# The strips of w_ada beside the scan: seven buffers in place of three, issued by ScalarE two blocks ahead

## The chip, the cores and the metric

The kernel runs as one program on the 8 cores of one Trainium2 chip. Each core has five engines with their own instruction streams: TensorE (PE, with weight loads shown as PEld), VectorE (DVE), ScalarE (ACT), GpSimd (POOL) and SyncE (SP, which here only starts transfers). Engines wait for each other by semaphores. Each stream is executed in order, so an instruction that waits holds up all behind it. SP and ACT can both start DMA transfers, each on its own queue. The metric is the device time in microseconds (us) of the slowest core, as a median of runs.

## The reference, cut to what matters

One layer of a streaming encoder is computed for a prompt of 2048 frames and a sample of 32. What matters here:

```
def trunk_layer(x, c, rwkv_prev, rwkv_s0, attend, P, l):
    mod = (jax.nn.silu(c) @ P["w_ada"][l] + P["b_ada"][l])[:, None, :]
    sh1, sc1, g1, sh2, sc2, g2 = jnp.split(mod, 6, axis=-1)
    h = modulate(x, P["norm_mix_g"][l], sh1, sc1)
    proj = h @ P["w_in"][l]
    ...
    y_r, s_new, last_row = rwkv7_branch(p_r, rwkv_prev, rwkv_s0, ...)
    ...
    x = x + g1 * (merged @ P["w_out"][l])
    h2 = modulate(x, P["norm_mlp_g"][l], sh2, sc2)
    x = x + g2 * (jnp.square(jax.nn.relu(h2 @ P["w_ff1"][l])) @ P["w_ff2"][l])
```

`w_ada` has 1024 rows and 6144 columns. Its first third gives `sh1` and `sc1`, which are needed at the start. The other 4096 columns (`g1`, `sh2`, `sc2`, `g2`) are needed only after the scan.

## The kernel before

Each core computes the whole prompt up to its own 256 frames and has its own copy of everything; cores do not exchange data. The stages follow each other: modulation and first norm, the projection by `w_in` for most frames, the scan (`build_rwkv`), the attention, the merge and the MLP.

The scan goes in turns of 128 frames, turns 1 to 16 for the prompt and turn 17 (`LAST`) for the sample. A turn is a chain of small products on TensorE (64 x 64), each of which waits for a copy or a mask that DVE or ACT makes of the product before. From turn 15 on (`OWN_TURN`) the output is computed too; at the end of such a turn TensorE turns the normed output (L1347), which waits for a chain over DVE, ACT (a square, L1543), POOL and DVE.

To fill TensorE's waits, `BesideScan` puts other products between the steps of a turn. They come in blocks, up to four a turn (quarters 0 to 3), numbered g; I call a block by turn and quarter, as (15,2). The first 41 blocks are what is left of the projection by `w_in` (L783). The last 11, from (13,2) to (16,3), are the late columns of the modulation: strips of 128 columns of `w_ada`, 512 KB each, 32 in all, three a block and two in the last (`ada_tiles`). Before the strip's first product TensorE waits for its transfer (`modulation_products`, L808).

The strips go through a ring of three buffers: the two halves of `w2_raw` (in the trace `w_raw`), through which the weights of the projection came, and `proj2_mixed` (in the trace `proj_mixed`). SP starts the transfers in the loop of its turns: after the row load of the turn (L1021) and, in turn 16, the store of the output of turn 15 (L1622), it calls `load_ada` for the block after each of four blocks. Strip a is started when strip a - 3 has been used (`ada_used`). After the last turn SP stores the last projected row as `p_shift` (L1599, 14 x 128 elements of 4 bytes) and the state.

ACT takes a finished block out of PSUM (`take`, `take_modulation`): two copies (L833), then a store of the two rows (L836). It does so at fixed places of its turn: behind the copies `N2` (quarter 0), `yt` (quarter 1; the trace says `wkv_Y`), `Q2` (quarter 2) and behind the last `SA` and `Oa` (quarter 3). The next things it does are, in quarter 1, the copies `Y2` (the trace says `wkv_power_turned`), in quarter 2 the copies `R2` (`wkv_R`), and in quarter 3 of turn 15 the square of the output and then the copies `Vp` and `Kt` of the next turn.

Of the kernel before, what the change touches and what calls it, by code (L numbers as in the profile page):

```python
# [27 lines left out]
P = 128  # L28
D = 1024
KD = D // P  # L30
# [139 lines left out]
class Map:  # L170


    def __init__(self, nc, start, held=None):
        self.nc, self.next, self.held, self.size = nc, start, held, 0

    def take(self, name, shape, dt=F32):
        size = int(np.prod(shape[1:])) * 4
        if self.held and self.next < self.held[1] and self.next + size > self.held[0]:
            self.next = self.held[1]
        t = self.nc.alloc_sbuf_tensor_at(name, list(shape), dt, offset=self.next)  # L180
        self.next += -(-size // 32) * 32
        return t
# [522 lines left out]
class BesideScan:  # L705
# [7 lines left out]
    def __init__(self, ctx, nc, k, room):  # L713
# [9 lines left out]
        self.raw, self.hi = room.take("w2_raw", [P, 2, KD, P]), room.take("w2_hi", [P, 2, KD, P], F32R)  # L723

# [7 lines left out]
        self.ada_loaded, self.ada_used = [sem(f"ada2_loaded{i}") for i in range(3)], sem("ada2_used")  # L732
        self.issued = 0

    def open(self, banks, room):
        self.banks = banks
        self.out, self.mixed_out = (room.take(n, [P, 2, w]) for n, w in (("proj2_out", NKEY // 2), ("proj2_mixed", KD * P // 2)))
        self.ring = [self.raw[:, 0], self.raw[:, 1], self.mixed_out[:, :, :].rearrange("p a b -> p (a b)").rearrange("p (k n) -> p k n", n=P)]

# [74 lines left out]
    def load_ada(self, sp, g):  # L814

        for a in self.ada_tiles(g) if len(self.blocks) <= g < self.nblocks else ():
            if a == 0:
                sp.wait_ge(self.lo_made, len(self.tiles))
                self.wait_mixed_stored(sp)
            if a >= len(self.ring):  # L820
                sp.wait_ge(self.ada_used, a - len(self.ring) + 1)
            sp.dma_start(self.ring[a % len(self.ring)], self.w_ada[:, :, self.ada[a] * P:(self.ada[a] + 1) * P]).then_inc(
                self.ada_loaded[a % len(self.ring)], 16)

    def take_modulation(self, act, g):
# [8 lines left out]
        ins.then_inc(self.taken, 1)  # L834
        act.wait_ge(self.taken, g + 1)
# [8 lines left out]
    def take(self, act, g):  # L844
# [14 lines left out]
        if self.ended(g) is not None:  # L859
            self.make_hi(act, n + 2)  # L860
            self.load(act, n + 3)

# [88 lines left out]
class Rwkv:  # L951
# [39 lines left out]
    def open(self, ctx, nc, room):  # L991
# [11 lines left out]
        self.beside.lo = room.take("w2_lo", [P, 2, KD, P], F32R)  # L1003
        self.state_rows, self.state_rows_in = sb("state_rows", (64, NP * P)), sb("state_rows_in", (64, NP * P))
# [600 lines left out]
def build_rwkv(nc, k):  # L1605


    with ExitStack() as ctx:
# [14 lines left out]
        with nc.Block() as block:  # L1623
            @block.sync
            def _(sp):
                beside.load(sp, 2)
                sp.dma_start(w.state_rows_in[:, :].rearrange("v (h k) -> v h k", k=HD), k.s_in.rearrange("h v k -> v h k")).then_inc(w.state_loaded, 16)
                for turn in turns:
# [9 lines left out]

                    for at in [(turn - 1, 3)] + [(turn, quarter) for quarter in range(3)]:
                        if beside.block(*at) is not None:  # L1640
                            beside.load_ada(sp, beside.block(*at) + 1)
# [854 lines left out]
```

## Time and profile before

| what | value |
|---|---|
| median of 3 runs | 1481.0 us (1479.08 to 1482.42) |
| the profiled execution | 1486.77 us |
| its slowest core, number 4, span | 1485.0 us |
| spans of the cores | 1468.1 to 1485.0 us |
| TensorE busy in the span | 1318.1 us (89%) |
| ACT busy in the span | 513.3 us (35%) |
| w_ada strips beside the scan | 22 through w_raw and 10 through proj_mixed, 512 KB each |
| their median time from issue to landing | 5.1 and 4.3 us |

The profile shows one execution. Its page gives the slowest core; the trace can be asked for every core. A row of the timeline is a run of like instructions of one engine, and where the engine stood idle before it, the row ends with that idle time and what released it. "issue" there means that nothing the profile shows was waited for.

### The profile page before, as it was taken

What the parts mean: (1) busy time and instruction counts of PE and PEld (TensorE: products, weight loads), DVE (VectorE), ACT (ScalarE), POOL (GpSimd) and SP (SyncE); (2) the same over time, 40 slices, a digit from 0 to 9 for tenths busy, and PEclk for the clock granted to TensorE, in tenths of its full rate; (3) what the DMA queues carried; (4) which work ended last, traced back from release to release, by engine and by line L of the source; (5) the groups of instructions that cost most, each with busy time, mean ns of one, the idle gap of its engine ahead of it and who ended that gap; (6) DMA issues with size and microseconds to landing.
All of it is one profiled execution on the core that took longest, in us unless ns stands there. A gap on an engine that the chain in (4) does not pass through costs nothing. (4 is left out here: it accounts for less than half of the span.)

```text
span 1485.0 us, 44310 instructions; the slowest of 8 cores (1468.1 to 1485.0 us)
## 1 busy us (share of the span) xinstructions
PE 1318.1 (89%) x19809; PEld 1194.6 (80%) x19809; DVE 751.8 (51%) x1699; ACT 513.3 (35%) x1144; POOL 323.0 (22%) x295
## 2 busy tenths in 40 slices
PE   4499999989999999999999989986536795999997
PEld 3398899988888898888889878875524695999996
DVE  0374443455654545454554445553546764666564
ACT  1474431223333333333333223322105643444433
POOL 0200001043343434244443223221102201000001
PEclk9699999999999999999999999998676897999998
DMA  8463132122221221122222245322164344455550
GB/s 237 121 201 102 55 110 74 50 58 61 64 75 37 65 61 55 51 66 62 63 74 62 59 118 147 103 75 52 12 174 148 116 138 113 142 164 164 161 166 32
DMA packets 210441, 144.33 MB, mean 97 GB/s; under 512 B 14038, under 2 KB 201796, under 8 KB 210252
## 3 DMA queue, kind: packets, MB, share of 16 engines
q1 hardware_dynamic: 166652, 109.36, 25.8%
q10 hardware_dynamic: 43600, 32.14, 7.4%
q8 instruction: 156, 2.56, 0.8%
q14 instruction: 33, 0.27, 0.1%
HBM read 119.14 MB, written 22.35 MB: 95 GB/s over the span
## 5 line engine op out<-in xcount | busy, mean ns | idle before, releaser
L783 PE MATMUL wkv_front<-h_hi_late,w_hi 128*128 128x400 f32 (+1 forms) x328 | 113.2, 345 | 0.0
L783 PE MATMUL wkv_front<-h_hi_late,w_lo 128*128 128x400 f32 (+1 forms) x328 | 111.0, 338 | 0.0
L783 PE MATMUL wkv_front<-h_lo_late,w_hi 128*128 128x400 f32 (+1 forms) x328 | 110.5, 337 | 0.0
L760 POOL TENSOR_TENSOR w_lo<-w_raw,w_hi 128x1024 fp32r<-128x1024 f32 x33 | 78.9, 2390 | 129.0 <-ACT w_hi L755 120.6
L2317 DVE TENSOR_TENSOR ff_lo<-ff_raw,ff_hi 128x1024 fp32r<-128x1024 f32 x64 | 78.4, 1225 | 42.0 <-ACT ff_hi L2266 42.0
L2027 PE MATMUL ff_ps<-h_hi,ff_hi 128*128 128x288 f32 x256 | 78.2, 305 | 14.0 <-DVE h_lo L2333 14.0
L2266 ACT ACTIVATE ff_hi<-ff_raw 128x1024 fp32r<-128x1024 f32 x64 | 67.5, 1054 | 55.8 <-PE ff_ps L2027 48.9
L1361 DVE TENSOR_TENSOR wkv_one_power<-wkv_x,two_identities 128x256 f32<-128x256 f32 x136 | 56.8, 419 | 50.3 <-PE wkv_x L1219 25.0
L2027 PE MATMUL proj_ps<-h_hi_late,h_hi_early 128*128 128x400 f32 (+1 forms) x216 | 78.4, 363 | 0.0
L2027 PE MATMUL proj_ps<-h_lo_late,h_hi_early 128*128 128x400 f32 (+1 forms) x216 | 77.9, 361 | 0.0
L2027 PE MATMUL proj_ps<-h_hi_late,h_lo_early 128*128 128x400 f32 (+1 forms) x216 | 77.7, 360 | 0.0
L2027 PE MATMUL ff_ps<-hidden_hi,ff_hi 128*128 128x288 f32 x256 | 76.4, 298 | 0.6 <-DVE ff_lo L2317 0.6
L2027 PE MATMUL ff_ps<-h_lo,ff_hi 128*128 128x288 f32 x256 | 76.4, 298 | 0.0
L2027 PE MATMUL ff_ps<-h_hi,ff_lo 128*128 128x288 f32 x256 | 76.2, 298 | 0.0
L2027 PE MATMUL ff_ps<-hidden_lo,ff_hi 128*128 128x288 f32 x256 | 75.5, 295 | 0.0
L2027 PE MATMUL ff_ps<-hidden_hi,ff_lo 128*128 128x288 f32 x256 | 75.4, 294 | 0.0
L1550 POOL TENSOR_TENSOR wkv_sum<-wkv_YT,two_identities 128x256 f32<-128x256 f32 x34 | 29.7, 874 | 204.2 <-DVE wkv_YT L1364 204.1
L783 PEld LDWEIGHTS wkv_front<-h_hi_late,w_hi 128*128 128x128 f32 x328 | 61.5, 188 | 5.2
L783 PEld LDWEIGHTS wkv_front<-h_hi_late,w_lo 128*128 128x128 f32 x328 | 61.6, 188 | 3.9
L547 ACT ACTIVATE rows_room<-proj_ps 128x384 f32<-128x384 f32 (+2 forms) x45 | 23.4, 519 | 119.5 <-PE proj_ps L2027 119.4
L783 PEld LDWEIGHTS wkv_front<-h_lo_late,w_hi 128*128 128x128 f32 x328 | 61.7, 188 | 3.5
L1436 DVE TENSOR_TENSOR state<-wkv_x,state 128x128 f32<-128x128 f32 x66 | 18.9, 286 | 85.5 <-PE wkv_x L1234 85.5
(354 smaller groups left out, 3642.2 us busy)
## 6 DMA issues: line engine op xcount, KB each, us to landing
ff_raw<-in_w_ff SPq DMA_DIRECT2D x64, 512.0 KB, 4.1
w_raw<-in_w_in ACTq DMA_DIRECT2D x30, 512.0 KB, 4.2
w_raw<-in_w_ada SPq DMA_DIRECT2D x22, 512.0 KB, 5.1
ada_w<-in_w_ada SPq DMA_DIRECT2D x8, 1024.0 KB, 15.6
x_rows<-in_x_window SPq DMA_DIRECT2D x16, 512.0 KB, 4.1
rows_mixed<-keep_proj SPq DMA_DIRECT2D x14, 576.0 KB, 4.5
w_raw<-in_w_in SPq DMA_DIRECT2D x12, 512.0 KB, 6.3
proj_mixed<-in_w_ada SPq DMA_DIRECT2D x10, 512.0 KB, 4.3
```

The lines of the kernel that those rows point to most:

```text
L547: act.activation(unmixed[:, g % 2, 0:width], ps[g % 2][:, 0:width], ACT.Copy).then_inc(taken, 1)
L760: pool.tensor_tensor(self.lo[:, n % 2], self.raw[:, n % 2], self.hi[:, n % 2].bitcast(F32), ALU.subtract).then_inc(self.lo_made, 1)
L783: mm = pe.matmul(self.bank(g)[:, 0:w], weights[:, n % 2, kk, :], h[:, kk, :], start=(kk == 0 and j == 0), stop=last)
L1361: op(dve.tensor_tensor(self.mine(out, g), self.slot(self.x[g], s), bcm(k.ii[:, :], 2 * CH), ALU.add), (name, g))
L1436: op(dve.tensor_tensor(S, self.slot_chunk(self.x[g], 0, c), S, ALU.add), ("Sa", c, g))
L1550: o.done(pool.tensor_tensor(self.mine(out, g), self.mine(x, g), bcm(k.ii[:, :], 2 * CH), ALU.add), (name, g), turn)
L2027: mm = pe.matmul(out, w(i), x(kt), start=(first and i == 0 and j == 0), stop=(last and i == n - 1 and j == 2))
L2266: hi_s.done(act.activation(whi[:, u % 2], raw[:, u % NRAW], ACT.Copy), u, 1)
L2317: lo_s.done(dve.tensor_tensor(wlo[:, u % 2], raw[:, u % NRAW], whi[:, u % 2].bitcast(F32), ALU.subtract), u, 1)
```

## The change

The ring gets seven buffers. The four new ones are the two halves of `w2_hi` and the two of `w2_lo`, which held the split weights of the projection and are free once its last block is done; two tensors (`ada2_room0`, `ada2_room1`) are laid over them. `load_ada` moves from SP to ACT: at the end of `take` and inside `take_modulation`, between the copies and the store, ACT starts the strips of the block after next (g + 2). The wait for `ada_used` is gone, since the taking of block g has waited for all strips up to that block, and strip a - 7 is one of them. The number of strips and of products is the same.

```diff
@@ BesideScan.__init__
+        self.strips = [nc.alloc_sbuf_tensor_at("ada2_room0", [P, 2, KD, P], F32, offset=room.where["w2_hi"])]
...
-        self.ada_loaded, self.ada_used = [sem(f"ada2_loaded{i}") for i in range(3)], sem("ada2_used")
+        self.ada_loaded, self.ada_used = [sem(f"ada2_loaded{i}") for i in range(7)], sem("ada2_used")
@@ open
         self.ring = [self.raw[:, 0], self.raw[:, 1], self.mixed_out[:, :, :].rearrange("p a b -> p (a b)").rearrange("p (k n) -> p k n", n=P)]
+        self.ring += [s[:, i] for s in self.strips for i in range(2)]
@@
-    def load_ada(self, sp, g):
+    def load_ada(self, act, g):
 
         for a in self.ada_tiles(g) if len(self.blocks) <= g < self.nblocks else ():
             if a == 0:
-                sp.wait_ge(self.lo_made, len(self.tiles))
-                self.wait_mixed_stored(sp)
-            if a >= len(self.ring):
-                sp.wait_ge(self.ada_used, a - len(self.ring) + 1)
-            sp.dma_start(self.ring[a % len(self.ring)], self.w_ada[:, :, self.ada[a] * P:(self.ada[a] + 1) * P]).then_inc(
+                act.wait_ge(self.lo_made, len(self.tiles))
+                self.wait_mixed_stored(act)
+            act.dma_start(self.ring[a % len(self.ring)], self.w_ada[:, :, self.ada[a] * P:(self.ada[a] + 1) * P]).then_inc(
                 self.ada_loaded[a % len(self.ring)], 16)
@@ take_modulation
         ins.then_inc(self.taken, 1)
+        self.load_ada(act, g + 2)
         act.wait_ge(self.taken, g + 1)
@@ take
             self.load(act, n + 3)
+        self.load_ada(act, g + 2)
@@ build_rwkv, sync
-
-                    for at in [(turn - 1, 3)] + [(turn, quarter) for quarter in range(3)]:
-                        if beside.block(*at) is not None:
-                            beside.load_ada(sp, beside.block(*at) + 1)
```

On SP, in turn 16 and behind it, the queue has stood like this before (`rows_mixed` is the row load of turn 17, `keep_yrT<-wkv_o` the store of an output):

```order
L1021 DMA rows_mixed_49<-keep_proj 128x14x32 [waits front_pool,front_dve,wkv_pe]
L1622 DMA keep_yrT<-wkv_o 128x4x128 [waits wkv_dve]
L822 DMA w_raw<-in_w_ada 128x8x128 [waits ada2_used] x2
L822 DMA proj_mixed<-in_w_ada 128x8x128 [waits ada2_used]
L822 DMA w_raw<-in_w_ada 128x8x128 [waits ada2_used] x2
L822 DMA proj_mixed<-in_w_ada 128x8x128 [waits ada2_used]
L822 DMA w_raw<-in_w_ada 128x8x128 [waits ada2_used] x2
L1599 DMA out_p_shift<-mask_le 128x14x1
L1602 DMA out_p_wkv<-state_rows 64x8x64 [waits state_kept]
```

and with the change, at the same place of SP:

```order
L1025 DMA rows_mixed_49<-keep_proj 128x14x32 [waits front_pool,front_dve,wkv_pe]
L1626 DMA keep_yrT<-wkv_o 128x4x128 [waits wkv_dve]
L1603 DMA out_p_shift<-mask_le 128x14x1
L1606 DMA out_p_wkv<-state_rows 64x8x64 [waits state_kept]
L1626 DMA keep_yrT<-wkv_o 128x4x128 [waits wkv_dve]
```

The strips are gone from between the store of the output of turn 15 and `p_shift`, which waits for nothing of its own.

On ACT, the end of turn 15 (quarter 3 and the start of turn 16) has stood like this before:

```order
L833 ACTIVATE proj_out<-wkv_front 2x3x64 [waits proj2_stored0,ada2_used]
L833 ACTIVATE proj_out<-wkv_front 2x3x64
L836 DMA keep_mod_rows<-proj_out 2x384 [waits proj2_taken]
L1543 ACTIVATE wkv_rhoS<-wkv_o 128x512 [waits wkv_dve]
L1488 ACTIVATE wkv_V<-wkv_y 128x256 [waits wkv_pe]
```

and with the change, at the same place of ACT:

```order
L834 ACTIVATE proj_out<-wkv_front 2x3x64 [waits proj2_stored0,ada2_used]
L834 ACTIVATE proj_out<-wkv_front 2x3x64
L823 DMA ada_room_2998<-in_w_ada 128x8x128
L823 DMA w_raw<-in_w_ada 128x8x128 x2
L838 DMA keep_mod_rows<-proj_out 2x384 [waits proj2_taken]
L1547 ACTIVATE wkv_rhoS<-wkv_o 128x512 [waits wkv_dve]
L1492 ACTIVATE wkv_V<-wkv_y 128x256 [waits wkv_pe]
```

Three strip transfers now stand ahead of the store and of the square of the output.

In quarter 2 of turn 15 ACT reads the same way with the change, ahead of the copies `wkv_R`:

```order
L834 ACTIVATE proj_out<-wkv_front 2x3x64 [waits proj2_stored1,ada2_used]
L834 ACTIVATE proj_out<-wkv_front 2x3x64
L823 DMA ada_room_64<-in_w_ada 128x8x128 x2
L823 DMA ada_room_2998<-in_w_ada 128x8x128
L838 DMA keep_mod_rows<-proj_out 2x384 [waits proj2_taken]
L1495 ACTIVATE wkv_R_2983<-wkv_y 128x2x64 [waits wkv_pe] x2
```

Before, the row with `keep_mod_rows` followed the two copies directly.

## Rows read from the trace of the kernel before

**Rows 1.** The list of cores: span, mean granted TensorE clock.

```profile
core 4: 1485.0 us, clock 0.939
...
core 7: 1481.5 us, clock 0.945
```

**Rows 2.** Timeline of TensorE, core 4: start, length, work, idle before and releaser.

```profile
909.31 0.68 PE L1219 MATMUL wkv_x<-wkv_power,wkv_power_turned 64*64 64x64 f32 x16
...
952.90 0.39 PE L808 MATMUL wkv_front<-proj_mixed,silu_c 128*2 128x64 f32 x8
...
954.77 0.21 PE L1219 MATMUL wkv_y<-wkv_sum,wkv_one_power 64*64 64x64 f32 x1 [0.41 <-issue]
...
956.53 1.15 PE L1219 MATMUL wkv_x<-wkv_sum,wkv_one_power 64*64 64x64 f32 x32
...
977.50 1.97 PE L1347 MATMUL wkv_front<-two_identities,wkv_o 64*64 64x64 f32 x32 [6.05 <-DVE wkv_o L1466]
...
1015.25 0.60 PE L808 MATMUL wkv_front<-proj_mixed,silu_c 128*2 128x64 f32 x8 [7.39 <-DMA proj_mixed<-in_w_ada]
...
1020.33 1.15 PE L1219 MATMUL wkv_x<-wkv_sum,wkv_one_power 64*64 64x64 f32 x32
...
1027.23 0.80 PE L1234 MATMUL wkv_x<-state,kap 64*64 64x64 f32 x10 [4.00 <-issue]
```

**Rows 3.** Timeline of TensorE, core 7, the same two places of turn 16.

```profile
1007.62 0.40 PE L808 MATMUL wkv_front<-proj_mixed,silu_c 128*2 128x64 f32 x8 [0.42 <-DMA proj_mixed<-in_w_ada]
...
1022.08 0.80 PE L1234 MATMUL wkv_x<-state,kap 64*64 64x64 f32 x10 [8.69 <-issue]
```

**Rows 4.** Timeline of TensorE, core 0, the second of these places.

```profile
1011.93 0.80 PE L1234 MATMUL wkv_x<-state,kap 64*64 64x64 f32 x10 [3.66 <-issue]
```

**Rows 5.** Timeline of SP's queue, core 4: start, length of the issue, transfer.

```profile
983.49 1.20 SPq L822 DMA_DIRECT2D w_raw<-in_w_ada  x2
984.74 1.50 SPq L822 DMA_DIRECT2D proj_mixed<-in_w_ada  x1
...
1004.00 0.37 SPq L822 DMA_DIRECT2D proj_mixed<-in_w_ada  x1
1007.00 1.26 SPq L822 DMA_DIRECT2D w_raw<-in_w_ada  x2
1008.30 9.18 SPq L1599 DMA_DIRECT2D out_p_shift<-mask_le  x1
```

**Rows 6.** DMA of core 4, 1004 to 1028 us: rate in 40 slices of 0.6 us.

```profile
GB/s 4 5 59 207 316 240 47 22 10 0 7 29 90 36 32 26 26 20 26 21 45 31 57 140 329 346 314 179 33 2 0 0 5 0 0 0 14 0 0 0
```

**Rows 7.** Strip transfers of core 4 issued from 1006 to 1010 us: time to landing.

```profile
DMA to landing us min/median/max: 13.1/15.3/17.4
```

**Rows 8.** Timeline of ACT, core 4: behind takings in turn 14 (three rows) and turn 15.

```profile
906.18 0.38 ACT L1488 ACTIVATE wkv_power_turned<-wkv_y 128x256 f32<-128x256 f32 x1 [0.43 <-PE wkv_y L1219]
...
918.11 0.53 ACT L1491 ACTIVATE wkv_R<-wkv_y 128x128 f32<-128x128 f32 x2 [3.61 <-PE wkv_y L1234]
...
928.99 0.39 ACT L1488 ACTIVATE wkv_V<-wkv_y 128x256 f32<-128x256 f32 x1 [2.29 <-PE wkv_y L1226]
...
958.73 0.23 ACTq L836 DMA_DIRECT2D keep_mod_rows<-proj_out  x1
960.41 0.51 ACT L1491 ACTIVATE wkv_R<-wkv_y 128x128 f32<-128x128 f32 x2 [1.72 <-PE wkv_y L1234]
...
972.18 0.23 ACTq L836 DMA_DIRECT2D keep_mod_rows<-proj_out  x1
973.31 0.63 ACT L1543 ACTIVATE wkv_rhoS<-wkv_o 128x512 f32<-128x512 f32 x1 [1.16 <-DVE wkv_o L1461]
```

**Rows 9.** Stretches of core 4: busy times, then granted clock, DMA share, GB/s.

```profile
1010.00:1020.00 10.00, 4.75 (x86) 4.42 (x88) 1.78 (x4) 0.77 (x2) 0.00 (x0) 0.50 0.60 89
1027.20:1030.50 3.30, 3.27 (x50) 2.60 (x51) 1.18 (x3) 0.55 (x2) 0.00 (x0) 0.50 0.00 0
```

**Rows 10.** The third of three strip issues at 827 us on SP, core 3.

```profile
L822 SPq DMA_DIRECT2D proj_mixed<-in_w_ada x1: 2037/2037/2037, 827.0 to 827.0; - x1
```

More of the change, by code:

```diff
@@ L173, in __init__ @@
     def __init__(self, nc, start, held=None):
-        self.nc, self.next, self.held, self.size = nc, start, held, 0
+        self.nc, self.next, self.held, self.where = nc, start, held, {}
     def take(self, name, shape, dt=F32):
@@ L180, in take @@
         t = self.nc.alloc_sbuf_tensor_at(name, list(shape), dt, offset=self.next)
+        self.where[name] = self.next
         self.next += -(-size // 32) * 32
@@ L1003, in open @@
         self.beside.lo = room.take("w2_lo", [P, 2, KD, P], F32R)
+        self.beside.strips.append(nc.alloc_sbuf_tensor_at("ada2_room1", [P, 2, KD, P], F32, offset=room.where["w2_lo"]))
         self.state_rows, self.state_rows_in = sb("state_rows", (64, NP * P)), sb("state_rows_in", (64, NP * P))
```

## The prediction

> **What bounds the kernel now.** I read the list of cores first. The kernel's time is that of its slowest core; in the profiled execution this is core 4, with 1485.0 us of span inside 1486.77 us, and core 7 is next with 1481.5 [rows 1]. The cores never wait for each other, so each one's own stalls decide. The stage that the change touches is the scan, turns 13 to 17, about 820 to 1090 us. Up to turn 13 TensorE hardly pauses, so I went through TensorE's rows in order of time from 860 to 1045 us and looked only for rows with an idle time in brackets.
>
> In core 4 three are large. TensorE stands 7.39 us before the third strip of block (16,2), released by the landing of that strip's DMA; 4.00 us in the middle of the group `state,kap` of the same turn, with "issue" as its releaser, which means that it waited for nothing the profile shows; and 6.05 us at the turning of the output of turn 15, for DVE [rows 2]. The first is the wait that the change addresses. The third is the normal latency of the output norm.
>
> The wait of 7.39 us is not in every core. The same strip costs core 7 only 0.42 us [rows 3]; of the eight cores only 3 and 4 wait for it for more than 1 us. So before the change most strips do arrive in time from three buffers, and only a disturbed one is expensive. The stall with "issue" is in every core at the same place of the program: 4.00 in core 4, 8.69 in core 7, 3.66 in core 0 [rows 2 to 4].
>
> What disturbs both is seen on SP's queue. The strip is issued at 1004.00, the last two follow from 1007.00 on, and behind them, at 1008.30, stands the store of `p_shift` [rows 5]. It moves 14 x 128 elements of 4 bytes, each for itself. Between about 1008 and 1018 us the transfer rate lies at 90 GB/s and less, where it reaches 316 before and 346 after [rows 6], and the last two strips take 13.1 and 17.4 us to land [rows 7]; the page's medians for strips are 4.3 and 5.1. I read the slow stretch as the small packets of all cores together. That is inference; the rows only show the coincidence.
>
> **The change, part by part.**
>
> *Strips out of SP, two blocks ahead on ACT.* The block that uses strips 27 to 29 is (16,2). Before, strip 29 goes out at 1004.00, one block ahead, when strip 26 has been used. After, all three go out with the taking of block (15,3), at 972.18 [rows 8], some 30 us before they are needed. The last two go out with the taking of (16,1), at about 1004.7. A landing of 17.4 us, the worst here [rows 7], is covered. So the 7.39 us go. So do the small ones (0.42 in core 7).
>
> After its wait TensorE ran at half clock: the granted clock from 1010 to 1020 us is 0.50, the 1.2 GHz level, after it had stood idle [rows 9]. The pieces of work from the eighth of strip 29 to the two groups `wkv_sum` took 1020.33 - 1015.25 = 5.08 us; the same pieces one turn earlier took 956.53 - 952.90 = 3.63, of which 0.41 idle, so 3.22 [rows 2]. That is 1.9 us more that go with the wait.
>
> *The store of `p_shift` moves forward.* SP now has nothing between the store of the output of turn 15 and `p_shift`. The strips that stood directly behind that store went out at 983.49 [rows 5], so this is when `p_shift` goes out, in place of 1008.30. If the stall with "issue" is caused by it, it leaves its present place: 4.00 us in core 4, and with it the half clock after it (granted 0.50 from 1027.2 to 1030.5 [rows 9]; by the ratio above, 3.3 us hold 3.3 x 1.9 / 5.1 = 1.2 us of loss). In core 7 it is 8.69, and I put the half clock between core 4's two, at 1.6. The same store then meets the start of turn 16. There TensorE has just stood for 6.05 us and starts slowly [rows 2], so its demand is lower, but it can stall again. No row shows a `p_shift` store at that place. Bounds: 0, and the whole of it (5.2 in core 4, 10.3 in core 7). I take 1.5 us, nearer to nothing, because the stall in the old place came where TensorE had run through a dense stretch of small products, and here it comes out of a pause.
>
> Of TensorE's stall the Trainium skill says something: in "Runtime: NRT & Kernel Launch", section "Instruction fetch mechanics", an engine's instructions are streamed in by its own DMA queue, block by block, and the cost is mostly hidden. By that rule alone the stall with "issue" would not be owed to DMA traffic, nothing would be won by moving the store, and the sum below would end 5.2 - 1.5 = 3.7 us higher in core 4. The trace speaks for traffic: the stall is long in all three cores just behind the store.
>
> *Strip issues on ACT.* 32 issues move to ACT's queue: three with each of ten takings, two with an eleventh. One alone is 0.37 us, but three in a row fill the queue: 983.49 to 984.74 + 1.50 = 2.75 us in core 4 [rows 5]; the third alone took 2.04 in core 3 [rows 10], which makes 1.20 + 2.04 = 3.2; if the third weren't held up (0.37, as at 1004.00), the three would take 1.6. I take 2.75. ACT works in order, so every copy behind the issues starts later, and TensorE waits for those copies. What covers it is ACT's idle time behind each taking:
>
> - Quarter 1 (turns 13 to 15). At 906.18 ACT copies `power_turned` [rows 8]. Behind three issues the copy would start at 908.9 and end at 909.3; TensorE needs it at 909.31 [rows 2]. Just covered: 0.1 us each, 0.3 in all.
> - Quarter 2, turns 13 and 14: ACT is idle 3.61 us ahead of `wkv_R` [rows 8], covered. Turn 15: the store is at 958.73, the copy `wkv_R` at 960.41 [rows 8]. ACT is free at 958.73 + 2.75 + 0.25 = 961.7: 1.3 us late, and TensorE waits for it at full price.
> - Quarter 3, turns 13 and 14: idle 2.29 us ahead of `wkv_V` [rows 8], so 0.7 late, but TensorE has a group of products of the next turn's front between; covered. Turn 15: the store is at 972.18, the square of the output at 973.31 [rows 8]. ACT is free at 975.2: 1.9 us late. This square is on the chain that TensorE waits for with its 6.05 us, so it is paid in full.
> - Turn 16: two strips only, 1.2 us, covered.
>
> Sum 3.5 us. At 1.6 us for three issues it would be 0.2 + 0.7 = 0.9; at 4.0 each of seven places (all but quarter 2 of turns 13 and 14) pays about 1.25 more: 12.
>
> The Trainium skill ("DMA: Bandwidth & Descriptors", section "Issuing engines are not separate DMA queues") says that issuing from a second engine only saves the time of the issuing sequencer, which is usually small beside the DMA itself. By it the 3.5 us would be near nothing and core 4 would end at 1472.0. The trace has 2.75 us for three issues against 13.1 to 17.4 or, undisturbed, 4.3 to 5.1 for a landing, so here it isn't small, and I keep the rows.
>
> *Row loads on SP* (turns 15 to 17) no longer stand behind strips and go out up to 30 us earlier. TensorE doesn't wait for them now. Nothing.
>
> *Seven buffers.* They lie over the split weights of the blocks that are done. No copy, no new wait. Nothing.
>
> **Sum.** Core 4: 1485.0 - 7.4 - 1.9 - 4.0 - 1.2 + 3.5 + 1.5 = 1475.5. Core 7: 1481.5 - 0.4 - 8.7 - 1.6 + 3.5 + 1.5 = 1475.8. So the slowest core goes from 1485.0 to 1475.8, and the profiled execution from 1486.8 to 1477.6, 0.6% less. The three timed runs have a median of 1481.0, 5.8 us under the profiled one. I take this to mean that a core isn't hit by the wait of 7.4 us and its tail in most runs, and let core 7's balance speak: 1481.0 - 5.7 = 1475.3. I say 1475.
>
> **The rivals.**
>
> *A, slower: ACT's queue blocks.* On ACT the issues sit ahead of copies that TensorE needs at once, on SP they delayed nobody. Seven places have less than 1 us of cover beyond 2.75, so each further us per three issues costs up to 7 us: 1475 + 7 x (t - 2.75). It decides from t = 4.0 (1484); at 4.3, 1486. For it: the 3.2 of core 3, and that the previous three strips may still be under way. Against: takings lie well apart (958.73 and 972.18 [rows 8]), and strips land in about 5.
>
> *B, no change: the stall moves with its cause.* `p_shift` at 983.5 costs TensorE what it costs at 1008. Core 7: 1481.5 - 0.4 + 3.5 = 1484.6, core 4: 1475.5 + 3.7 = 1479.2; against 1485.0 nothing is won, so 1481. For it: the stall follows the store in every core. Against: the lower demand at the turn's start.
>
> *C, faster than forecast:* no stall in the new place and the ACT issues covered as the low bound has it: 1475.3 - 1.5 - 2.6 = 1471.2, or down to 1468 where the late cores are commonly hit by the strip wait.
>
> **How the numbers follow.** About 0.2% (3 us) is what a measurement of this kernel can tell from no change. My forecast has a chance of 0.5, C 0.2, B 0.16, A 0.14. Forecast and C are faster: 0.7. B is the same: 0.16. A is slower: 0.14. The range of 1468 to 1483 takes in C's low end and B, and leaves out A and what is below. For the forecast and C alone it would be 1468 to 1478.
>
> **What would show it.** Right: no TensorE row released by a strip's DMA between 860 and 1045 us; `p_shift` at about 983; no "issue" gap of several us in `state,kap` of turn 16; on ACT three strip issues of some 2.7 us together behind each taking, the copy `wkv_R` of turn 15 1.3 us later against its taking, and the wait at the turning of turn 15's output at about 7.9 in place of 6.05. Wrong: a new gap of 3 us or more at the start of turn 16 (B), or ACT issues of over 4 us for three and TensorE rows released by ACT in quarters 1 and 3 (A). What would upset it all is a slowest core that loses its time elsewhere.

## The result, and the profile after

The changed kernel takes 1488.0 us (median of 20 runs) beside 1481.0 for the kernel before on the same chip. Some executions of every kernel are some per cent longer, with a lower clock on one half of the chip; the ratios here and below leave them out. The ratio to the kernel before is 1.0036, with a 95% interval of 1.0021 to 1.0051: slower by about 5 us, where I had forecast 1475 and a gain. The one profiled execution of each doesn't show this. The slowest core of the changed kernel has 1483.9 us, that of before 1485.0 [rows 1]. One execution's slowest core says little here, since neighbouring runs differ by more than the effect.

The list of cores, after (span, mean granted TensorE clock):

```profile
core 3: 1483.9 us, clock 0.943
core 4: 1474.1 us, clock 0.946
```

So below I compare the cores' mean as well. The program of each engine is the same on every core, so I numbered TensorE's matmuls and took the time between certain numbers from the trace, averaged over the eight cores. This is worked out by me, not a view of the profile. Turn 13 begins near matmul 12500 and turn 16 near 15700; `p_shift` was at 16500 to 17000 and is now at 15500 to 16000. `s_shift`, which the change leaves alone, falls in 17000 to 17400. A column headed -16000 begins where the one before it ends.

```
us, mean of 8 cores          0-8000  12500-15500  -16000  -16500  -17000  -17400
before                        610.7        120.2    26.5    18.9    37.6    47.4
after                         610.1        125.3    35.1    17.7    27.9    47.4
after minus before             -0.6         +5.1    +8.6    -1.2    -9.7     0.0
```

The table is the result in one line: 9.7 us go where the store was, 8.6 come where it now is, 5.1 come ahead of it, and the stretch with the wait for the strip gives back 1.2. The waits for that strip add up to 2.1 us as a mean of the eight cores (0.2 to 0.7 in six of them, 6.4 in core 3, 7.4 in core 4).

The table rests on one execution of each kernel. In the five profiled kernels with three buffers and no pacing, the stretch 12500 to 15500 takes 118.5 to 120.4 us, though nothing is changed there, and `s_shift`'s stretch takes 44.5 to 47.4 in the kernels that store it as before. So a difference of under 2 to 3 us between two kernels shows little by itself.

The places that answer to [rows 2], TensorE of core 3, after (start, length, work, idle before and releaser):

```profile
907.09 0.68 PE L1223 MATMUL wkv_x<-wkv_power,wkv_power_turned 64*64 64x64 f32 x16 [1.35 <-ACT wkv_power_turned L1492]
...
910.55 0.33 PE L1223 MATMUL wkv_y<-wkv_sum,wkv_one_power 64*64 64x64 f32 x5 [1.53 <-issue]
...
963.03 0.45 PE L1238 MATMUL wkv_y<-wkv_R,wkv_QT 64*64 64x64 f32 x8 [1.25 <-ACT wkv_R L1495]
...
981.78 1.97 PE L1351 MATMUL wkv_front<-two_identities,wkv_o 64*64 64x64 f32 x32 [8.15 <-DVE wkv_o L1470]
...
990.15 0.33 PE L1230 MATMUL wkv_y<-two_identities,kh 64*64 64x64 f32 x3 [0.84 <-issue]
...
992.23 0.27 PE L1230 MATMUL wkv_y<-two_identities,kh 64*64 64x64 f32 x2 [1.74 <-issue]
...
1002.27 0.94 PE L1157 MATMUL wkv_front<-rows_mixed,g_up 128*128 128x128 f32 x6 [1.25 <-issue]
```

No row is released by a strip's transfer any more, and `state,kap` of turn 16 has no gap. In their place stand short waits for ACT in turns 14 and 15, the turning of the output at 8.15 in place of 6.05, and a start of turn 16 that is broken up where it ran through before. Core 4 has the same in another form, TensorE waiting for rows that DVE makes:

```profile
995.92 2.08 PE L1157 MATMUL wkv_front<-rows_mixed,g_up 128*128 128x128 f32 x8 [3.67 <-DVE rows_mixed L1097]
```

SP's queue, core 3, after, answers to [rows 5]. `p_shift` goes out right behind the output of turn 15, and its issue takes 1.33 us. The 9.18 of [rows 5] were not the rule: behind the same two strips it took 9.5 in core 3 and 1.0 to 1.5 in the other six cores before.

```profile
987.35 0.36 SPq L1626 DMA_DIRECT2D keep_yrT<-wkv_o  x1
987.76 1.33 SPq L1603 DMA_DIRECT2D out_p_shift<-mask_le  x1
```

What the store does to the DMA engines can now be seen without a strip beside it. DMA of core 3, after, 984 to 1006 us: tenths of busy time and rate, in 40 slices of 0.55 us, and the packets:

```profile
DMA  0100000006949679999990200000000000000010
GB/s 0 30 0 0 0 0 0 0 0 215 183 5 8 7 10 17 6 14 11 9 20 0 30 0 0 0 0 0 0 0 0 0 0 0 0 0 0 0 30 0
DMA packets 2340, 0.33 MB, mean 15 GB/s; under 512 B 1824, under 2 KB 2336, under 8 KB 2336
```

The 10th and 11th slice are the 256 KB of `yrT`. In the ten slices behind them, 5.5 us, the DMA engines are 4 to 9 tenths busy and move 5 to 20 GB/s: 7 KB of output in 1792 packets. It looks like the low stretch of [rows 6] with the strips away. TensorE is busy for 1.90 of the 5 us from 988 to 993, in which `yrT` and the store both fall, and then runs at half clock. Stretches of core 3, after, answer to [rows 9] (busy time of each engine, granted clock, DMA share, GB/s):

```profile
988.00:993.00 5.00, 1.90 (x27) 1.26 (x26) 1.44 (x5) 0.66 (x2) 1.31 (x2) 0.98 1.10 49
993.00:1000.00 7.00, 6.92 (x105) 6.85 (x107) 1.61 (x4) 1.04 (x4) 0.00 (x0) 0.52 0.52 7
```

ACT of core 3, after, answers to [rows 8] and to my 2.75 us:

```profile
901.67 0.37 ACTq L823 DMA_DIRECT2D ada_room<-in_w_ada  x1
...
902.08 0.60 ACTq L823 DMA_DIRECT2D ada_room<-in_w_ada  x1
902.71 2.08 ACTq L823 DMA_DIRECT2D w_raw<-in_w_ada  x1
904.83 1.69 ACTq L838 DMA_DIRECT2D keep_mod_rows<-proj_out  x1
906.56 0.66 ACT L1492 ACTIVATE wkv_power_turned<-wkv_y 128x256 f32<-128x256 f32 x2 [4.24 <-issue]
...
974.09 2.08 ACTq L823 DMA_DIRECT2D w_raw<-in_w_ada  x2
976.21 1.33 ACTq L838 DMA_DIRECT2D keep_mod_rows<-proj_out  x1
977.59 0.63 ACT L1547 ACTIVATE wkv_rhoS<-wkv_o 128x512 f32<-128x512 f32 x1 [3.26 <-issue]
```

The three strips take 3.1 us here; over the eight cores and all takings it is 1.9 to 3.6, with a median of 2.4, near what I had. The store of 3 KB behind them takes 1.69 (0.45 to 2.5 over the cores, median 1.2); it took 0.23 in [rows 8], and I had kept it at that. From the first strip to the copy it is 906.56 - 901.67 = 4.9 us.

### The profile page after: what moved, and what is told of

Same layout as the page of the kernel before. It is cut to its first block and busy times, and to the rows that moved or that the text cites. A ratio compares the mean times of both kernels' runs of the same rounds, so it can differ in the third digit from the quotient of the medians.

```text
span 1483.9 us, 44310 instructions; the slowest of 8 cores (1473.0 to 1483.9 us)
## 1 busy us (share of the span) xinstructions
PE 1313.1 (88%) x19809; PEld 1191.6 (80%) x19809; DVE 751.6 (51%) x1699; ACT 512.2 (35%) x1144; POOL 323.8 (22%) x295
## 5 line engine op out<-in xcount | busy, mean ns | idle before, releaser
L548 ACT ACTIVATE rows_room<-proj_ps 128x384 f32<-128x384 f32 (+2 forms) x45 | 23.5, 523 | 120.4 <-PE proj_ps L2027 120.4
L1492 ACT ACTIVATE wkv_power_turned<-wkv_y 128x256 f32<-128x256 f32 x68 | 24.4, 381 | 112.1 <-PE wkv_x L1223 87.9
```

Of the source, the lines that this page charges most:

```text
L548: act.activation(unmixed[:, g % 2, 0:width], ps[g % 2][:, 0:width], ACT.Copy).then_inc(taken, 1)
L1492: a.done(act.activation(self.mine(out, g), self.slot(self.yb[g], s), ACT.Copy), (name, g), turn)
```

## The experiments

I began with two theories. **Theory 1:** the loss is `p_shift`, which stalls TensorE wherever it meets it. **Theory 2:** the loss is ACT, held up by its issues. The times are given as ratios to the kernel before, from runs on the same chip.

**Store `p_shift` in turn 8, in the changed kernel and in the kernel before.** In both, SP issues it behind the rows of turn 9:

```
+                    if turn == 8:
+                        sp.wait_ge(beside.mixed, beside.nmixed)
+                        w.store_shift(sp, LAST - 1, k.p_shift)
```

> The changed kernel, with one thing moved: SP starts the store of p_shift in turn 8 of the scan, between dense 400-column products, in place of at the start of turn 16. Theory 1 (the store of 1792 single elements stalls TensorE wherever dense small products run beside it): the hesitant stretch of turn 16 in which the changed kernel stands in pieces of 0.8 to 2.5 us and runs at half clock goes, 8 to 10 us, and nothing like it appears in turn 8, so about 1477, a ratio of 0.996 to 0.998. Theory 2 (the changed kernel is slower because ACT's queue is blocked by strip issues, and the place of p_shift doesn't matter): 1486, a ratio of 1.003 to 1.004.

> The kernel before, with the store of p_shift alone moved to turn 8; strips as before, three buffers, on SP. Theory 1: the gap with 'issue' of 3.7 to 8.7 us in the group state,kap of turn 16 and the half clock behind it go in every core, 5 to 10 us: 1472 to 1476, a ratio of 0.994 to 0.997. Theory 2: the gap is one of instruction supply alone and stays, 1481, ratio 1.000.

Measured: 1.0020 (1.0002 to 1.0038) with the change, 0.9979 (0.9960 to 0.9998) without. By the table, 16500 to 17000 falls from 37.6 to 28.3 us without the change, and 15500 to 16000 from 35.1 to 27.9 with it. Both are the store leaving. But matmuls 7000 to 7500, which take 22.7 us in every other profiled kernel, take 29.6 with the change and 30.0 without: the store costs 7 us there too, some three quarters of what it cost in turn 16. So both ratios lie above the ranges of theory 1. The gap between the two kernels, 0.4%, is not the store's, so theory 1 isn't all.

**The kernel before, with `p_shift` alone moved to where the change puts it**, strips as before and now behind it:

```
                     if turn > OWN_TURN:
                         store(sp, turn - 1)
+                        w.store_shift(sp, LAST - 1, k.p_shift)
```

> The kernel before, with the store of p_shift alone moved to where the change puts it, right behind the store of the output of turn 15; strips as before. Theory 1 in the form that the stall moves with its cause: the gap in state,kap of turn 16 goes, a stretch of pieces and half clock of 8 to 10 us appears at the start of turn 16, together 0 to 3 us slower: 1481 to 1484. My prediction's form (1.5 us in the new place): 1475. Theory 2: 1481 with the gap where it was.

Measured: 1.0058 (1.0040 to 1.0077), matmuls 15500 to 16000 in 38.9 us. That is some 9 us where theory 1 had 0 to 3. The move alone is no better than the whole change, though it leaves ACT and the three buffers as they were. The strips now stand behind the store in SP's queue. SP's queue, where the third strip's issue takes 10.00 us, and TensorE of core 7 of this kernel:

```profile
974.30 0.51 SPq L1597 DMA_DIRECT2D out_p_shift<-mask_le  x1
974.85 1.78 SPq L822 DMA_DIRECT2D w_raw<-in_w_ada  x2
976.68 10.00 SPq L822 DMA_DIRECT2D proj_mixed<-in_w_ada  x1
```

```profile
996.08 0.36 PE L1219 MATMUL wkv_x<-wkv_Ad,wkv_AdT 64*64 64x64 f32 x1 [9.10 <-issue]
```

**The changed kernel, with ACT's own store ahead of the strips:**

```
         ins.then_inc(self.taken, 1)
-        self.load_ada(act, g + 2)
         act.wait_ge(self.taken, g + 1)
         act.dma_start(self.k.mod_rows[...], self.out[...]).then_inc(...)
+        self.load_ada(act, g + 2)
```

> The changed kernel, with the store of the two rows (keep_mod_rows) issued ahead of the three strips in place of behind them. Theory 2 (ACT's queue is blocked for 4.2 us a taking, 1.2 to 1.7 of which is the store that waits for room behind the strips): each taking is 1.3 us shorter, TensorE's waits for wkv_power_turned, wkv_R, wkv_Kt and for the square shrink, 4 to 6 us in all: 1481, a ratio of 0.999 to 1.001. Theory 1 alone: no change against the changed kernel, ratio 1.003 to 1.004.

Measured: 1.0026 (1.0007 to 1.0044), between the two expectations and within the error of either. The table gives 121.2 us in 12500 to 15500 in place of 125.3.

**`p_shift` and `s_shift` in another form.** If 1792 packets are what costs, the store should become cheap once it has few. TensorE turns the last values into rows beside the state, in a bank that has room, and each store now stands behind the store of the state:

```
+            for i in range(2):
+                mm = pe.transpose(self.f[1][0:RT, (NP + 2 * i) * C:(NP + 2 * i + 2) * C], self.k.last[:, :, i], ident[:, :])
...
+                dve.tensor_copy(self.state_rows_in[0:RT, 0:2 * P], self.f[1][0:RT, NP * C:NP * C + 2 * P]).then_inc(self.shift_kept, 1)
...
-        sp.dma_start(shift.rearrange("(r p) -> p r", p=P), self.k.last[:, :, turn - LAST + 1],
-                     allow_slow_non_contiguous=True).then_inc(self.state_stored, 16)
...
+        sp.dma_start(shift.rearrange("(r p) -> r p", p=P), self.state_rows_in[0:RT, i * P:(i + 1) * P]).then_inc(self.state_stored, 16)
```

> The kernel of before, with p_shift and s_shift stored in another form: TensorE turns the two columns of last values into 14 rows of 128 in turn 15, and each store moves 14 rows of 512 bytes in place of 1792 elements of 4 bytes. Nothing is changed in the strips. Theory 1 (the small elements of the store stall TensorE behind its instruction fetch, wherever the store is put): the stall of turn 16 goes from every core and nothing comes in its place, matmuls 16500 to 17000 in 28 to 29 us in place of 37.6; 1470 to 1474, ratio 0.993 to 0.996, and below that of the kernel in which p_shift was stored in turn 8 (0.998). Theory 2 (the stall was of the place in the program, not of the form of the store): ratio 0.999 to 1.001.

> The changed kernel, with the same new form of the two stores. Theory 1 (of the changed kernel's loss the store has some 9 us in matmuls 15500 to 16000, and three or more strips and a store in a row on ACT have the rest): 0.004 above the version of before with the same stores, as the two kernels with p_shift in turn 8 lay apart, so a ratio of 0.997 to 1.000 to before. Theory 2 (all of the loss is the store's new place): the same time as the version of before with the new stores, or less, 0.992 to 0.996.

Measured: 0.9869 (0.9845 to 0.9892) for the kernel before with these stores, 19 us, more than theory 1 had said, because `s_shift` cost about as much as `p_shift`: 10.8 us by this table, and 8 to 9 against the 44.5 to 45.8 us of the other kernels with the old stores:

```
us, mean of 8 cores          12500-15500  -16000  -16500  -17000  -17400
before                             120.2    26.5    18.9    37.6    47.4
before, rows                       120.4    25.8    17.2    27.4    36.6
after, rows                        124.0    27.9    16.0    27.3    36.9
```

SP and TensorE of core 3, kernel before with the new stores:

```profile
1031.94 0.63 SPq L1607 DMA_DIRECT2D out_p_shift<-state_rows_in  x1
```

```profile
1007.21 0.40 PE L808 MATMUL wkv_front<-proj_mixed,silu_c 128*2 128x64 f32 x8 [1.68 <-DMA proj_mixed<-in_w_ada]
...
1012.59 0.68 PE L1235 MATMUL wkv_x<-state,kap 64*64 64x64 f32 x16
```

`state,kap`, which had gaps of 3.66 to 8.69 us [rows 2 to 4], has none. A strip wait stays, 1.68 us. `p_shift` goes out later than before as well (1008.89 in core 3 of the kernel before), so form and place change together for it. `s_shift` stays nearly where it was (1058.86 for 1055.71 in core 3), and its stretch gets shorter too; that the form is what counts rests on this one. The changed kernel with the new stores takes 0.9885 (0.9864 to 0.9907), below what either theory had, and not separable from 0.9869 by the timing; in the table it is 3.6 us behind up to matmul 15500 and 2.1 more up to 16000, where the turning of the output of turn 15 falls.

**Half of `p_shift`,** the kernel before with the other half left out, one profiled execution:

```
+        some = slice(0, RT // 2) if turn < LAST else slice(0, RT)
```

> The kernel of before in which the store of p_shift writes only half of its 1792 elements of 4 bytes, in the same place; the other half of p_shift is left out. If the stall of turn 16 goes with the number of small elements, matmuls 16500 to 17000 take 32 to 33 us (37.6 with all, 27.4 with none). If it hangs on there being such a store at all, 36 to 38. If the stall is there only once a queue overflows, 27 to 29.

Measured: 35.3 us in 16500 to 17000, in none of the three ranges and nearest to the second. Half the elements leave 7.9 of the 10.2 us, so the stall doesn't look proportional to their number; but it is one execution, and its cores range from 30.9 to 40.3.

**The strips on SP, with seven buffers and two blocks ahead.** This leaves ACT out of it, with the old and the new stores. From the fourth strip on SP also waits until the projection's last block is taken, since the new buffers hold its weights until then:

```
+            if a >= 3:
+                sp.wait_ge(self.taken, len(self.blocks))
+            if a >= len(self.ring):
+                sp.wait_ge(self.ada_used, a - len(self.ring) + 1)
...
                     if turn > OWN_TURN:
                         store(sp, turn - 1)
+                    for at in [(turn - 1, 3)] + [(turn, quarter) for quarter in range(3)]:
+                        if beside.block(*at) is not None:
+                            beside.load_ada(sp, beside.block(*at) + 2)
```

> The seven buffers, with the strips issued by SP as before the change, but two blocks ahead in place of one; p_shift is stored where it was before the change and in its old form. Theory 1 (ACT's own time for the issues is what the change lost beside the store): ratio 0.998 to 1.001, the strip wait of turn 16 is gone on the cores that had it, the stall with the store stays on all. Theory of the prediction (the wait for the strip costs its 7.4 us in each run): 0.994 to 0.996. If seven buffers with two blocks ahead are themselves bad, 1.002 or more.

> Seven buffers with the strips on SP two blocks ahead, and the new form of the two stores. Theory 1: with the store cheap there is nothing for the strips to stand behind, so within 0.001 of the version of before with the same stores, 0.993 to 0.996; matmuls 16500 to 17000 in 28 to 29 us. If the buffers are worth something by themselves (the strip wait is there without the store too): 0.990 to 0.992.

Measured: 1.0038 (1.0017 to 1.0060) with the old stores, 0.9881 (0.9863 to 0.9899) with the new. The first is the third of its cases, the second lies below both of its ranges, 0.0012 above the three-buffer kernel with the same stores. That is as slow as with ACT. The Trainium skill ("DMA: Bandwidth & Descriptors", section "Issuing engines are not separate DMA queues") says that a second issuing engine saves the issuing sequencer's time and no more; by that rule the two should differ little, and the runs agree: 0.9881 and 0.9885. So theory 2 fell in its form: TensorE loses 4.1 us more up to matmul 15500 with the old stores (124.3 against 120.2) and 4.5 with the new, although ACT issues no strip. Where it loses them is another matter. On SP the losses stand at single matmuls, the same ones on all cores, with "issue" as their releaser: at 14146, 2.1 to 3.8 us pass from the matmul before it in each of the eight cores, nearly all of it idle. TensorE of core 6 there, and the stretches around it:

```profile
912.39 0.44 PE L1241 MATMUL wkv_y<-wkv_RH,wkv_XT 64*64 64x64 f32 x7
916.38 0.45 PE L1241 MATMUL wkv_y<-wkv_RH,wkv_XT 64*64 64x64 f32 x9 [3.55 <-issue]
```

```profile
905.00:907.00 2.00, 2.00 (x72) 1.88 (x68) 0.56 (x2) 0.38 (x1) 1.27 (x1) 1.00 0.50 124
...
911.00:913.00 2.00, 1.83 (x57) 1.51 (x52) 1.12 (x3) 0.00 (x0) 0.00 (x0) 1.00 0.93 253
913.00:915.00 2.00, 0.00 (x0) 0.00 (x0) 0.00 (x0) 0.00 (x0) 0.00 (x0) 1.00 0.89 257
915.00:917.00 2.00, 0.62 (x17) 0.52 (x16) 0.00 (x0) 0.37 (x2) 0.00 (x0) 1.00 1.10 303
```

The next to last figure of a stretch is the DMA share: it lies at 0.9 to 1.1 while TensorE stands, behind three strips issued from 909.66. In the trace's packets, one instruction queue carries blocks of 16 KB, 156 on each core, which I take for TensorE's since no other engine has nearly as many instructions. On this core they start at 900.1, 904.5, and then only at 913.9, 2.5 us ahead of the matmul. The packet itself took 1.0 us, as ever; it started late. It is so on all eight cores: matmul 14146 starts 2.3 to 2.7 us behind the start of such a block, and that block starts 7.4 to 9.8 us behind the one before it. With three buffers and the new stores the block comes 5.0 to 6.1 us behind the last, and TensorE doesn't stand. Hence **theory 3:** a burst of transfers fills the DMA engines and TensorE's next block of instructions comes late. (That the block waits behind the strips is inferred; the packets show only that it starts late while the engines are full.) The Trainium skill ("Runtime: NRT & Kernel Launch", section "Instruction fetch mechanics") has instructions streamed by DMA, with a cost that is mostly hidden; here it isn't hidden in such stretches.

The kernel before has this stall already, at the first strips in turn 13, on all eight cores (1.7 to 3.6 us). TensorE of core 4 there, and the stretches ahead of it, with the DMA share at 0.92 to 1.13; here too the block starts 2.4 to 2.6 us ahead of the matmul on every core:

```profile
877.24 0.48 PE L1234 MATMUL wkv_x<-state,kap 64*64 64x64 f32 x4 [3.63 <-issue]
```

```profile
870.00:872.00 2.00, 2.00 (x60) 1.65 (x57) 0.00 (x0) 0.96 (x4) 0.00 (x0) 1.00 0.92 228
872.00:874.00 2.00, 1.54 (x37) 1.08 (x33) 1.37 (x5) 0.00 (x0) 0.00 (x0) 1.00 0.97 268
874.00:876.00 2.00, 0.00 (x0) 0.00 (x0) 0.00 (x0) 0.00 (x0) 0.74 (x1) 1.00 1.13 320
```

The stall behind `p_shift` doesn't have this mark. In the kernel before, TensorE starts again at `state,kap` of turn 16 4.4 to 7.0 us behind the start of its last block in six cores and 2.9 in core 5, and stands elsewhere in core 2. So which transfer TensorE lacks behind the small elements isn't shown.

**Take the burst away.** One strip at a time, SP waiting until the last one has landed:

```
+            if a:
+                sp.wait_ge(self.ada_loaded[(a - 1) % len(self.ring)], 16 * ((a - 1) // len(self.ring) + 1))
             sp.dma_start(self.ring[...], ...)
```

It was put into the seven-buffer kernel two blocks ahead, into the three-buffer kernel with the new stores, into the seven-buffer kernel one block ahead (`+ 1` for `+ 2` above), and into the kernel before as it is. One block ahead without pacing was run too, and the changed kernel with the new stores and ACT's store first.

> Seven buffers, strips on SP two blocks ahead, new form of the stores, and one thing more: before each strip SP waits until the strip before it has landed, so that one strip is on its way at a time. Theory 3 (three strips asked for in a row fill the DMA engines, and TensorE's instruction fetch starts late behind them: with seven buffers unpaced TensorE stood 2.1 to 3.8 us at one and the same matmul, 14146, on all cores, with the DMA share at 0.9 to 1.1, and matmuls 14000 to 14250 took 14.6 us against 10.3 with three buffers): 10.3 to 11.5 us there, 10 to 11 in 13250 to 13500 (13.0 unpaced), and a ratio of 0.985 to 0.987. Theory 2 (the buffers or the lead cost it by themselves): 14.6 stays, 0.988.

> The kernel of before with the new form of the stores, and the same pacing with its three buffers. Theory 3: three buffers already pace most strips, since a strip waits for its buffer; what is left of stalls at matmuls 13005 and 13133 (1.1 to 5.0 us a core) shrinks in part: 0.984 to 0.987. Rival: a paced strip now lands too late and TensorE waits for it by name: 0.988 to 0.992, with waits put down to the strips' transfers.

> Seven buffers, strips on SP, new form of the stores, but one block ahead as before the change, unpaced. Theory 3 (the burst is what costs): three strips still go out in a row, so as with two ahead, 0.987 to 0.989, with matmuls 12500 to 15500 in 122 to 125 us (120.3 with three buffers). If the lead of two blocks is what costs: 120 to 121 us and 0.986 to 0.987.

> The changed kernel (strips on ACT two blocks ahead, seven buffers) with the new form of the stores and with ACT's own 3 KB store issued ahead of the strips. The store no longer waits 1.2 to 1.7 us for room behind them, three times in the stretch: 0.001 below the changed kernel with the new stores, 0.987 to 0.988, matmuls 12500 to 15500 in 121 to 122.5 us in place of 124. Theory 3 leaves the bursts' own stalls in it: not below 0.986.

> Seven buffers, strips on SP one block ahead, one strip on its way at a time, new form of the stores. With two blocks ahead the paced SP stood behind its strips and asked for the next turn's rows so late that TensorE waited 10.5 to 11.8 us for them; with one block ahead the three-buffer kernel has no such wait. Theory 3 (bursts alone cost, buffers don't): no stall of over 3 us in matmuls 12500 to 15500, 118 to 120 us there as with three paced buffers, ratio 0.984 to 0.987. If the seven buffers cost something by themselves: 123 us or more, 0.988.

> The kernel of before, with its stores in the old form, and nothing changed but that SP waits for each strip to land before it asks for the next. Theory 3: the pacing is worth 1 to 3 us in matmuls 12500 to 14000 (58.8 against 62.4 with the new stores), the stall with the store stays: ratio 0.997 to 1.000. Rival: a strip behind the store now lands later still, 1.001 to 1.003.

Measured, all but the last with the new stores (the two columns of us are means of the cores, between matmul numbers):

```
                                12500-15500   14000-14250   ratio to before
three buffers                         120.4          10.3   0.9869 (0.9845 to 0.9892)
seven, ACT, two ahead                 124.0          12.9   0.9885 (0.9864 to 0.9907)
seven, ACT, two ahead, store first    121.9          10.9   0.9858 (0.9776 to 0.9940)
seven, SP, two ahead                  124.9          14.6   0.9881 (0.9863 to 0.9899)
seven, SP, two ahead, paced           126.9          10.6   0.9895 (0.9829 to 0.9960)
seven, SP, one ahead                  122.1          10.1   0.9916 (0.9877 to 0.9955)
three buffers, paced                  119.1          12.4   0.9845 (0.9797 to 0.9894)
seven, SP, one ahead, paced           114.7          11.3   0.9833 (0.9774 to 0.9893)
before, paced (old stores)            119.3          12.5   0.9995 (0.9962 to 1.0028)
```

Of the six ratios with an expectation of their own, two lie in the range of theory 3, two some 0.001 below (0.9858 and 0.9833), and two above: two ahead, paced (0.9895), and one ahead, unpaced (0.9916). The intervals with the new stores are up to 0.016 wide, so what follows is read from the profiles.

- Two ahead, paced: the stall at 14146 is gone (14.6 to 10.6 us), as theory 3 has it. But SP, standing behind its strips, asks for the next rows late, and TensorE waits for them. SP and TensorE of core 0:

```profile
859.04 13.69 SPq L829 DMA_DIRECT2D ada_room<-in_w_ada  x4
877.02 4.74 SPq L829 DMA_DIRECT2D w_raw<-in_w_ada  x2
881.86 0.52 SPq L1030 DMA_DIRECT2D rows_mixed<-keep_proj  x1
```

```profile
891.12 1.87 PE L1147 MATMUL wkv_front<-pair_ones,kk_squares 128*128 128x2 f32 x8 [10.50 <-POOL kk_squares L1041]
```

- One ahead, unpaced: the stall leaves 14146 and stands in 13750 to 14000 (12.1 us for 8.5); over 12500 to 17000 the two sum to 194.7 and 194.8. On all eight cores TensorE stands there at matmul 13893, with "issue" as its releaser, and goes on 2.2 to 2.7 us behind the start of a block, as at 14146. So the stall goes where the burst goes, whatever the lead. The ratio, 0.9916, is above the 0.989 that I had as the upper end.
- Three buffers, paced: the rival came in part. TensorE now waits for strips by name, 3.7 to 9.7 us a core (6.0 as a mean) between 855 and 1045 us, 0.9 to 2.4 of it in 14000 to 14250 (12.4 us for 10.3), and up to 15500 it gains 1.3 us, no more than two executions differ by.
- One ahead, paced, seven buffers: 114.7 us, the least of all and below the 118 to 120 expected, against 119.1 with three paced buffers. The turn 13 stall is gone on all cores, with its block starting 3.3 to 5.4 us ahead of the matmul, and the named waits for strips are 3.4 us a core as a mean. Those of core 5 are few, one of them below. So in this one execution the buffers as such cost nothing and are worth some 4 us once the bursts are gone, mostly because TensorE waits less for paced strips:

```profile
913.76 0.39 PE L811 MATMUL wkv_front<-w_raw,silu_c 128*2 128x64 f32 x8 [0.55 <-DMA w_raw<-in_w_ada]
```

- Pacing alone on the kernel before is no difference that can be measured (0.9995); its table gains 0.9 us up to 15500, which is within the spread.
- ACT's store first is worth 2.1 us of the 3.6 in the table, and 4.1 of 5.1 with the old stores; the timings don't separate it from the kernels without.

The paced seven-buffer kernel with the new stores has the lowest median, 1457.6 us where before has 1478.8 on the same chip. Its interval overlaps with that of the three-buffer kernel with the new stores, so what is shown faster than before and after is the pair of new stores. That pacing and buffers add to it rests on the profiles.

## Why the prediction was wrong

**Strips out of SP, two blocks ahead.** Right in what it did: no strip is waited for. Wrong in weight: 7.4 + 1.9 us was core 4's in one execution. I had noted that only two cores of eight had the wait, and still let the sum stand on it for core 4; for core 7 I had 0.4. The mean of all cores is 2.1.

**The stall with "issue" in turn 16.** Right in the main: it was the store's, and it left: 37.6 to 27.9 us, where my terms were 5.2 in core 4 and 10.3 in core 7. It was not in every core at the same place, as I wrote from three cores: core 2 stood at other matmuls of the turn (3.07 and 1.85 us). And the stall of 3.63 us in turn 13 of core 4, with "issue" too and in the stretch that I went through, I passed over. It stands behind strips with no store near, and it was a row that spoke against sending more strips together.

**"The same store then meets the start of turn 16", 1.5 us.** This is the step that failed. The store's new place costs 8.9 us: matmuls 15500 to 16500 take 35.1 + 17.7 us in the changed kernel and 27.9 + 16.0 in the changed kernel with the store in turn 8 or in rows. (Of the table's +8.6 up to 16000, 1.4 are there without the store, from the later turning of the output, and 1.7 of the store's cost lie behind 16000.) My bounds were 0 and 5.2 or 10.3, and I chose near the lower end because TensorE comes out of a pause there. The trace held no row for that choice. In three places of the program the store cost 7 to 10 us. At its new place the DMA engines are 4 to 9 tenths busy for 5.5 us, TensorE stands in pieces, with "issue" or for rows that come late, and half clock follows. The nearest row was the stall at 1008 us itself, and it should have been carried over whole; that was rival B, to which I gave 0.16.

**Strip issues on ACT, 3.5 us.** Too small by the store behind them, as far as the profiles show. I kept it at 0.23 us behind a full queue, where it took 0.45 to 2.5. The turning of the output stood at 8.15 in place of my 7.9, near enough, and seen on all cores (from matmul to matmul 7.7 to 8.4 us with the new stores, against 6.27); quarter 1 cost 1.35 in turn 14 of core 3 in place of 0.1.

**"Seven buffers. No copy, no new wait. Nothing."** This failed too. A strip that waits for its buffer was in part an accidental pacing. Without it three and more go out in a row, and the SP runs show 4.1 us lost to that without any work on ACT, and a ratio of 1.0038 (1.0017 to 1.0060). How the 5.1 us ahead of matmul 15500 divide between ACT's delay and the bursts isn't settled: both kernels lose the same, at other matmuls.

**Sum.** With the measured means, -1.2 - 9.7 + 8.6 + 5.1 = +2.8 us, against +5.3 timed (1.0036 x 1481.0); the interval reaches down to 3.1. The remaining 2.5 us are open: outside these stretches the two profiled executions differ by 0.6 us or less in each.

**The rivals.** Slower came, through B's mechanism and the missing pacing, more than through A's. A's condition, over 4 us for three strips, didn't come (1.9 to 3.6); with the store behind them ACT was held about as long as A had it, but with the strips on SP the time was the same.

## What to carry to other kernels

A store of single 4-byte elements should be priced by the stall that it causes, not by its 7 KB. Moved to another busy stretch it took most of its stall along (7 to 9 us of 10); changing its form was worth more than any place tried. Before giving a prefetch more buffers, ask what paced it until now: a wait for a buffer may be what keeps the DMA engines free for instructions. A small DMA issued behind large ones on a compute engine costs that engine the wait for the queue (here 1.2 us on the median), not its own 0.2 us. And an "issue" gap of some us behind large transfers is worth a look on all cores before more of them are sent out together.

## What the runs showed of the hardware

- 1792 elements of 4 bytes, 7 KB, kept the DMA engines of a core 4 to 9 tenths busy for 5.5 us at 5 to 20 GB/s. As 14 rows of 512 bytes each the two stores took 0.63 us each to issue, and 10.2 and 8 to 11 us of TensorE's time went.
- Instruction blocks of 8 KB, on a second instruction queue, took 0.3 to 0.6 us as a rule in the kernel before, and 3.0 to 8.7 in seven of the eight cores right behind the store, in the same 20 us in which TensorE stood with "issue". Behind the store at its new place none took over 1.5 us, though TensorE stood there too.
- Behind bursts of strips, the large "issue" gaps in TensorE's row stood at the same matmul on all eight cores, 2.2 to 2.7 us behind the start of a 16 KB instruction block. So they belong to a place in the instruction stream, and which of these places stalls changed with the transfers of the moment. The gaps behind the store of single elements were not bound to one matmul in this way.
